# Cache copies move into later turns of a feed-forward, squares ahead of the sample outputs, and two gated products ahead of a weight cut

## The chip, the cores and the metric

The kernel runs on one core of one Trainium2 chip. The metric is the device time of one execution in microseconds; the median of several executions is compared.

## The reference

One inference step of a two-layer decoder trunk: attention and then a SwiGLU feed-forward, retention and then a second feed-forward. It runs for a prompt of 1024 tokens and for 8 sample tokens with the same float32 weights. Besides the two activations it returns the caches, which for the samples are the old cache shifted by one row with the new row appended.

```python
def rmsnorm(x, g):
    xf = x.astype(jnp.float32)
    y = xf * lax.rsqrt(jnp.mean(xf * xf, axis=-1, keepdims=True) + EPS)
    return (y * g.astype(jnp.float32)).astype(x.dtype)

def swiglu(h, w_gate, w_up, w_down):
    return (jax.nn.silu(h @ w_gate) * (h @ w_up)) @ w_down

# mixer_a_sample, for each head group g
    cat = jnp.concatenate([buf, jnp.stack([k[:, :, g], v[:, :, g]], axis=2).astype(buf.dtype)], axis=1)
    new_bufs.append(cat[:, T:])
# mixer_a_prompt
    rows.append(jnp.stack([k[:, :, g], v[:, :, g]], axis=2)[:, S - keep:])

# reference, for each of the two layers i
    xp = xp + yp
    xs = xs + ys
    xp = xp + swiglu(rmsnorm(xp, ffn_norm[i]), f_w_gate[i], f_w_up[i], f_w_down[i])
    xs = xs + swiglu(rmsnorm(xs, ffn_norm[i]), f_w_gate[i], f_w_up[i], f_w_down[i])
```

## The kernel before

The residual stays in SBUF, transposed, with 1032 tokens in the free dimension. Every float32 product is made of three passes over a high and a low part: ScalarE writes the high part of an operand, VectorE subtracts to get the low one, and TensorE multiplies. A feed-forward runs its 11 blocks of 256 hidden columns twice, first for the upper half of the tokens (`h=1`) and then for the lower (`h=0`), so it has 22 turns; a turn takes a gate, an up and a down block of 1 MB each through three `raw` slots that GpSimd loads (L550) when the slot is free. The first turn of each half uses plain block products (`plain_turn`, L1690), the others seven products of summed blocks (L1660), whose summed weights GpSimd makes (`combinations`, L569 to L574); the down projection is L1420, and VectorE adds its results into the residual (L2280). `f_prod` counts finished products, 14 a turn. Between attention and the first feed-forward stands the attention's out projection (L1420 too), while ScalarE squares the finished residual columns (L1097), GpSimd adds the squares up (L559, L562) and TensorE sums them over partitions (L1391). The SP queue issues the cache copies, DRAM to DRAM, as soon as it has issued the last loads of the attention (L797, L802, L803). Every engine works in its program's order, waits on semaphores included.

Of the kernel before, what the change touches and what calls it, by code (L numbers as in the profile page):

```python
# [35 lines left out]
ACT = mybir.ActivationFunctionType  # L36
# [4 lines left out]
KC = D // P  # L41
NS, NP = 8, 1024
# [12 lines left out]
NB = 6  # L55
# [6 lines left out]
J_WO = J_QKV + G * QKV_J  # L62
# [36 lines left out]
PRODS, DOWNS = 14, 2 * KC  # L99
# [19 lines left out]
def drain(j, i=0, per=0):  # L119

    return i * (per // NB) + (j // NB + 2)
# [71 lines left out]
def trunk(nc, x, w, c, kv_cache, state_in, y, kv_p, kv_s, ret_p, ret_s, scratch):  # L193
# [3 lines left out]
    def sb(name, shape, dt=F32, scope=None):  # L197
        return (scope or ctx).enter_context(nc.sbuf_tensor(name, shape, dt))

    def sem(name):  # L200
        return ctx.enter_context(nc.semaphore(name))
# [25 lines left out]
    oH = sb("oH", [P, 4, T], F32R, top)  # L227
# [54 lines left out]
    aHF = sb("aHF", [P, 6, KH * GW], scope=A)  # L282
    aF = sb("aF", [P, 6, KH * GW], scope=A)
    w_gate_f = sb("w_gate_f", [P, 7, 2, BW], scope=A)
    A.close()
    sq1 = aHF[:, 2, :].rearrange("p (b t) -> p b t", b=2)
    acc1 = aHF[:, 3, :]
    rr1 = aHF[:, 5, 0:2 * GW].rearrange("p (g t) -> p g t", g=2)
    w_ops, w_ops_f = (w_gate, w_up), (w_gate_f, w_up_f)

# [81 lines left out]
    ps = ctx.enter_context(nc.psum_tensor("ps", [P, 8, 512], F32))  # L372
# [6 lines left out]
    drained = [sem(f"drained{b}") for b in range(NB)]  # L379
# [15 lines left out]
    f_prod, f_down, f_drain = sem("f_prod"), sem("f_down"), sem("f_drain")  # L395
# [13 lines left out]
    c_max, c_step, cm_done, cw_exp, co_ready, co_turned, o_hi, o_lo = (sem(n) for n in ("c_max", "c_step", "cm_done", "cw_exp", "co_ready", "co_turned", "o_hi", "o_lo"))  # L409
# [4 lines left out]
    b_scored, b_turned, b_step, b_exp, b_pturned, b_masked, b_pv, b_diag, b_out = (  # L414
        sem(n) for n in ("b_scored", "b_turned", "b_step", "b_exp", "b_pturned", "b_masked", "b_pv",
                         "b_diag", "b_out"))
# [40 lines left out]
    def ffn_round(n):  # L457

        return (U_FFN0 if n == 1 else U_FFN1) // SLOTS

    def squares_before(e):

        return KC * e if e < 2 else KC * (e + TG)
# [13 lines left out]
    def stat(n, h):  # L477

        return (n - 1) + (1 - h)
# [40 lines left out]
    with nc.Block() as block:  # L520
# [152 lines left out]
        def _(sp):  # L673
# [32 lines left out]
            for n in range(TILES):  # L706
                pp, m, b = n // MT, M_ORDER[n % MT], n % QB
# [86 lines left out]
                bv_load(m)  # L794

            for g in range(G):
                sp.dma_start(kv_s[g][:, 0:kv_s[g].shape[1] - 1, :], kv_cache[g][:, 1:, :]).then_inc(copied, 16)  # L797

            for g in range(G):
                n = kv_p[g].shape[0]  # L800
                for s in range(2):
                    sp.dma_start(kv_p[g][:, s, :], qkv_dram[g, 1 + s, T - n:T, :]).then_inc(copied, 16)  # L802
                    sp.dma_start(kv_s[g][:, kv_s[g].shape[1] - 1, s * AW:(s + 1) * AW], qkv_dram[g, 1 + s, 0:NS, :]).then_inc(copied, 16)  # L803
# [121 lines left out]
        def _(act):  # L925
# [55 lines left out]
            for n in range(TILES):  # L981
                pp, m, b = n // MT, M_ORDER[n % MT], n % NB
# [8 lines left out]
                if pp % 3 < 2:  # L991
                    k = qk_tiles % 2
# [90 lines left out]
            act.wait_ge(co_turned, NP // P)  # L1083
            cols = slice(NS + C_ORDER[-1] * P, NS + (C_ORDER[-1] + 1) * P)
            act.activation(oH[:, :, cols], ps[:, 6, :].rearrange("p (c t) -> p c t", c=4), ACT.Copy).then_inc(o_hi, 1)
            act.wait_ge(b_out, 1)
            act.activation(oH[:, :, 0:NS], ps[:, 7, 0:4 * NS].rearrange("p (c t) -> p c t", c=4), ACT.Copy).then_inc(o_hi, 1)

            def f_squares(n, h, sq_, j0=None):

                before, cols, wide = squares_before(stat(n, h)), slice(HALF0[h], HALF0[h] + 2 * HALF_W[h]), 2 * HALF_W[h]
                for k in range(KC):
                    if j0 is not None:
                        act.wait_ge(drained[(j0 + KC + k) % NB], drain(j0 + KC + k))
                    if k >= 2:
                        act.wait_ge(sq_used, before + max(2, k - 1))
                    act.activation(sq_[:, k % 2, 0:wide], xT[:, k, cols], ACT.Square).then_inc(sq_ready, 1)  # L1097

            def rest_square(n, k):

                before, cols = squares_before(stat(n, 0)), slice(HALF0[0], HALF0[0] + 2 * HALF_W[0])
                out = acc2[:, 0:2 * HALF_W[0]] if k == 0 else rr2[:, :, :].rearrange("p g t -> p (g t)")
                if k >= 2:
                    act.wait_ge(sq_used, before + k)
                act.activation(out, xT[:, k, cols], ACT.Square).then_inc(sq_ready, 1)
# [135 lines left out]
            def ffn(n, j0, last):  # L1241

                r0, n0 = ffn_round(n), ffn_turn0(n)
                r1, n1 = r0 + FG, n0 + FG
                if n == 1:
                    act.wait_ge(b_pv, 1)
                cut_whole(0, r0, 0)
                f_squares(n, 1, sq1, j0)
                f_roots(n, 1, rr1, (6, 7))
                part_hi(n, 1, 0, n0)  # L1250
                part_hi(n, 1, 1, n0)
                act.wait_ge(job_done, j0 + 2 * KC + 6)
                cut_whole(1, r0, 0)
                plain_turn(n, 1, r0, n0)
                for i in range(1, FG):
                    ffn_turn(1, r0, n0, i, second=i == 1, root=(n, i - KC) if KC <= i < KC + 2 else None, square=(n, i) if i < KC else None,
                             next_lead=n if i == FG - 1 else None)
                plain_turn(n, 0, r1, n1)
                ffn_turn(0, r1, n1, 1, second=True)
                with act.Fori(2, FG - 1) as i:  # L1260
                    ffn_turn(0, r1, n1, i)
                ffn_turn(0, r1, n1, FG - 1, final=True)
                last_turn_rest(0, r1, n1)
# [614 lines left out]
        def _(dve):  # L1878
# [74 lines left out]
            for n in range(TILES):  # L1953
                pp, m, b = n // MT, M_ORDER[n % MT], n % NB
# [14 lines left out]
                k, heads = qk_tiles % 2, 2 if m == 0 else H  # L1969
# [218 lines left out]
            def a_lo(n, h, s):  # L2188

                dve.wait_ge(h_hi, parts_before(stat(n, h)) + 5 + s)  # L2190
                dve.wait_ge(f_prep, preps(n, h, SUM4))
                hi, lo = a_parts(h, SUM_Q[s])
                tt(lo, a_sum(h, SUM_Q[s]), hi, ALU.subtract).then_inc(h_lo, 1)
# [14 lines left out]
            def cut_combined(u, r0, i):  # L2208

                dve.wait_ge(hi_ready[u], at(1, 1, i, r0))  # L2210
                wv = w_ops[u]
                tt(wv[:, 3:7, 1, :], w_ops_f[u][:, 3:7, 1, :], wv[:, 3:7, 0, :], ALU.subtract).then_inc(lo_ready[u], 1)
# [38 lines left out]
            def plain_gated(h, n0, i, x):  # L2251

                width = HALF_W[h]
                dve.wait_ge(f_act, at(ACTS, PLAIN_SILU[x], i, n0))
                dve.wait_ge(f_prod, at(PRODS, 7 + (1, 7, 3, 2)[x], i, n0))
                tt(ut[:, x, 0:width], ps[:, PLAIN_BANK[x], 0:width], gt[:, x, 0:width], ALU.mult).then_inc(f_post, 1 if x else 11)  # L2256
# [12 lines left out]
            def hidden_lo(h, n0, i, count, x, f, g):  # L2269

                width = HALF_W[h]
                dve.wait_ge(f_act, at(ACTS, count, i, n0))
                tt(hidL[:, f, g, 0:width], ut[:, x, 0:width], hidH[:, f, g, 0:width], ALU.subtract).then_inc(hid_ready, 1)
# [8 lines left out]
            def plain_turn(n, h, r0, n0):  # L2282

                if not h:
                    hidden_lo(1, n0 - 1, 0, 11, 1, 1, 1)
                    hidden_lo(1, n0 - 1, 0, 12, 2, 0, 1)
                    part_lo(n, h, 1)
                    scaled(n, h, 2, rr2, n0 - FG)
                    scaled(n, h, 3, rr2, n0 - FG)
                    released(dve, n0 - FG, 6)  # L2290
                    part_lo(n, h, 2)
                    part_lo(n, h, 3)
                    cut_down(2, r0 - 1, 0)
                    cut_whole(1, r0, 0)
                    first_sum(n, h)
                    f_drains(1, n0 - 1, 0, 0, range(KC))
                second_sum(n, h)
                third_sum(n, h)
                fourth_sum(n, h)
                cut_plain(0, n0 + 1, 0)  # L2300
                cut_combined(0, r0 + 1, 0)
                a_lo(n, h, 0)
                a_lo(n, h, 1)
                plain_gated(h, n0, 0, 0)
                plain_gated(h, n0, 0, 3)
                hidden_lo(h, n0, 0, HIDDEN[0], 0, 0, 0)
                hidden_lo(h, n0, 0, HIDDEN[1], 3, 1, 0)
                plain_gated(h, n0, 0, 2)
                plain_gated(h, n0, 0, 1)
                if not h:  # L2310
                    f_drains(1, n0 - 1, 0, 1, range(4))
                a_lo(n, h, 2)
                if not h:
                    f_drains(1, n0 - 1, 0, 1, range(4, KC))
                a_lo(n, h, 3)
# [394 lines left out]
```

## Time and profile before

| | us |
|---|---|
| median of 3 executions | 3141.06 (3131.3 to 3141.91) |
| profiled execution, its own time | 3136.87 |
| its span in the profile | 3135.2 |
| TensorE busy | 3009.1 (96% of the span) |
| VectorE busy | 1979.8 (63%) |
| ScalarE busy | 1202.0 (38%) |
| GpSimd busy | 716.8 (23%) |
| granted TensorE clock, mean | 0.984 of full speed |

| part of the chain that ended last | share of the span |
|---|---|
| TensorE | 82% |
| VectorE | 5% |
| DMA | 5% |
| ScalarE | 2% |
| GpSimd | 1% |

TensorE is busy nearly all the time, so a change is worth what it takes from TensorE's idle time or adds to it. The waits view names for each idle stretch the instruction that ended it: "PE ps L1391 <- POOL aHF L562" says that the matmul of line 1391 stood still until GpSimd's instruction of line 562 was done.

### The profile page before, as it was taken

The numbers are of one execution on the slowest core, as the hardware profiler recorded it, in microseconds if no ns is written. First come the engines' busy times: TensorE is split into PE (matmuls) and PEld (weight loads), VectorE is DVE, ScalarE is ACT, GpSimd is POOL, SyncE is SP. The second block draws the span as 40 slices with busy tenths as digits, with TensorE's granted clock in tenths as the row PEclk, the third lists the DMA queues.
The fourth block names the chain that finished last, engine by engine and source line by source line (L and its number), as shares of the span: only waits on it lengthen the run. The fifth ranks groups of instructions, "written<-read, shape, count | busy, mean of one in ns | idle before, by whom it ended". The sixth has DMA issues, their size and how long they took to land.

```text
span 3135.2 us, 59256 instructions
## 1 busy us (share of the span) xinstructions
PE 3009.1 (96%) x22638; PEld 2802.1 (89%) x22638; DVE 1979.8 (63%) x3811; ACT 1202.0 (38%) x2650; POOL 716.8 (23%) x643
## 2 busy tenths in 40 slices
PE   9999999877999999997999999999999999999999
PEld 7877878756999999997898989888889999999999
DVE  6564736566777887777331313167667877787776
ACT  6343436634343433334122221345434443443432
POOL 0000001003444244443000000011112544324441
PEclk9999999978999999999999999999999999999999
DMA  6222256576323232222223132286763222232221
GB/s 231 94 95 90 80 178 186 149 266 256 138 94 108 82 108 94 106 95 86 87 86 115 58 130 96 99 275 203 232 196 116 108 94 107 92 122 98 98 103 67
DMA packets 162522, 400.83 MB, mean 128 GB/s; under 512 B 19792, under 2 KB 72176, under 8 KB 137960
## 3 DMA queue, kind: packets, MB, share of 16 engines
q1 hardware_dynamic: 134984, 200.20, 19.0%
q0 software_dynamic: 27360, 198.19, 17.9%
q8 instruction: 119, 1.95, 0.3%
q14 instruction: 59, 0.48, 0.0%
HBM read 324.37 MB, written 101.76 MB: 136 GB/s over the span
## 4 chain that ended last, share of the span: by engine, by line
PE 82%; DVE 5%; DMA 5%; ACT 2%; SPq 2%; issue 2%; POOL 1%; DVEq 0%; ACTq 0%; POOLq 0%
PE ps L1420 33%; PE ps L1660 25%; PE ps L1442 18%; DMA ret_s<-zS 2%; PE ps L1558 1%; PE ps L1690 1%; DMA raw<-in_w 1%; PE ps L1433 1%; DMA chunk<-g_cols 1%; PE ps L1519 1%; PE ps L1837 1%; PE ps L1537 1%; PE ps L1832 0%; DVE sc L2004 0%; ACT sc L1031 0%
## 5 line engine op out<-in xcount | busy, mean ns | idle before, releaser
L1420 PE MATMUL ps<-hidH,wHL 128*128 128x260 f32 (+1 forms) x2816 | 521.2, 283 | 22.0 <-DVE xT L2280 16.5
L1442 PE MATMUL ps<-wHL,hH 128*128 128x512 f32 x1664 | 525.7, 397 | 3.9 <-DVE qn L1974 2.5
L1420 PEld LDWEIGHTS ps<-hidH,wHL 128*128 128x128 f32 x2816 | 440.1, 189 | 24.2 <-DVE xT L2280 18.4
L1420 PE MATMUL ps<-hidL,wHL 128*128 128x256 f32 (+1 forms) x1408 | 396.9, 282 | 0.0
L1442 PEld LDWEIGHTS ps<-wHL,hH 128*128 128x128 f32 x1664 | 310.5, 188 | 84.2 <-issue 10.4
L1420 PE MATMUL ps<-hH,wHL 128*128 128x344 f32 x1536 | 368.5, 322 | 13.2 <-DVE hL L1890 11.3
L2280 DVE TENSOR_TENSOR xT<-ps,xT 128x260 f32<-128x260 f32 (+1 forms) x704 | 275.9, 419 | 88.3 <-PE ps L1420 85.7
L1442 PE MATMUL ps<-wHL,hL 128*128 128x512 f32 x832 | 329.5, 396 | 0.0
L1884 DVE TENSOR_TENSOR wHL<-raw,wHL 128x2048 fp32r<-128x2048 f32 x55 | 126.4, 2298 | 312.3 <-ACT wHL L932 312.1
L550 POOL DMA_DIRECT2D raw<-in_w x144 | 80.2, 557 | 939.0 <-DVE wHL L2217 340.5
L1420 PEld LDWEIGHTS ps<-hH,wHL 128*128 128x128 f32 x1536 | 267.5, 189 | 16.6 <-issue 12.1
L1660 PE MATMUL ps<-aH,w_gate 128*128 128x256 f32 (+1 forms) x1920 | 268.7, 282 | 7.8 <-DVE ut L2256 7.4
L1660 PE MATMUL ps<-aH,w_up 128*128 128x256 f32 (+1 forms) x1920 | 269.2, 282 | 1.1 <-DVE u L2224 1.1
L1420 PEld LDWEIGHTS ps<-hidL,wHL 128*128 128x128 f32 x1408 | 265.3, 188 | 0.0
L1660 PEld LDWEIGHTS ps<-aH,w_gate 128*128 128x128 f32 x1920 | 246.0, 189 | 8.8 <-issue 8.4
L1660 PEld LDWEIGHTS ps<-aH,w_up 128*128 128x128 f32 x1920 | 246.6, 188 | 2.2 <-DVE u L2224 2.0
L1420 PE MATMUL ps<-hL,wHL 128*128 128x344 f32 x768 | 246.3, 321 | 0.0
L932 ACT ACTIVATE wHL<-raw 128x2048 fp32r<-128x2048 f32 x56 | 106.9, 1908 | 292.5 <-PE ps L1420 209.1
L1153 ACT ACTIVATE hidH<-ut 128x260 fp32r<-128x260 f32 (+1 forms) x176 | 68.2, 415 | 348.8 <-DVE ut L2267 324.7
L1442 PEld LDWEIGHTS ps<-wHL,hL 128*128 128x128 f32 x832 | 156.3, 188 | 37.0
L1420 PE MATMUL ps<-yH,wHL 128*128 128x344 f32 x768 | 185.2, 322 | 0.0
L1660 PE MATMUL ps<-aL,w_up 128*128 128x256 f32 (+1 forms) x960 | 153.7, 282 | 0.0
(293 smaller groups left out, 5856.5 us busy)
## 6 DMA issues: line engine op xcount, KB each, us to landing
raw<-in_w POOLq DMA_DIRECT2D x188, 1024.0 KB, 5.1
qkv_rows<-ot SPq DMA_DIRECT2D x72, 256.0 KB, 2.0
zS<-in_state_in SPq DMA_DIRECT2D x32, 512.0 KB, 4.7
ret_s<-zS SPq DMA_DIRECT2D x32, 512.0 KB, 5.1
kv_s<-in_cache SPq DMA_DIRECT2D x2, 8160.0 KB
qkv<-qkv_rows SPq DMA_DIRECT2D x48, 256.0 KB, 4.3
g_cols<-rw SPq DMA_DIRECT2D x48, 172.0 KB, 2.4
v_rows<-rw SPq DMA_DIRECT2D x32, 256.0 KB, 2.1
```

The lines of the kernel that those rows point to most:

```text
L550: pool.dma_start(raw[:, s, :], w[bass.ds(r * SLOTS + ((before - again) * SLOTS + s), 1)].rearrange("a p n -> (a p) n"))\
L932: act.activation(wH[:, s, :], raw[:, s, :], ACT.Copy).then_inc(hi_ready[s], 1)
L1153: act.activation(hidH[:, f, g, 0:HALF_W[h]], ut[:, x, 0:HALF_W[h]], ACT.Copy).then_inc(f_act, 1)
L1420: mm = pe.matmul(out, lhs[k][a], rhs[k][b], start=(k == 0 and q == 0), stop=(k == n - 1 and q == 2))
L1433: mm = pe.matmul(ps[32 * j:32 * j + NS, b, 0:P], xs[:, kc, :], raw[:, s, kc % 4 * AW + j * P:kc % 4 * AW + (j + 1) * P], start=(kc == 0), ...
L1442: mm = pe.matmul(ps[:, b, :], x_[:, kc, c0:c0 + P], w_[:, s, kc % 4 * AW:(kc % 4 + 1) * AW], start=(kc == 0 and q == 0), stop=(kc == KC - ...
L1519: mm = pe.matmul(ps[:, 2 + x // 2, (x % 2) * 256 + hf * P:(x % 2) * 256 + (hf + 1) * P], aq[rows, x % 4, :], ak[rows, (f + 1 + hf) % 2, x ...
L1537: mm = pe.transpose(ps[:, 6 + n % 2, (x % 2) * 256 + hf * P:(x % 2) * 256 + (hf + 1) * P], sc[:, a % 2, x, hf * P:(hf + 1) * P], ident[:, :])
L1558: mm = pe.matmul(ps[:, 2, x * DH:(x + 1) * DH], pt[:, x, hf, :], qkv[:, unit_slot(a - 1 + hf), 2, hd * DH:(hd + 1) * DH], start=(hf == hal ...
L1660: mm = pe.matmul(out, wv[:, W_OP[q], a, kc * P:(kc + 1) * P], parts[b][:, kc, :], start=(P_FRESH[q] and kc == 0 and n == 0), stop=(kc == K ...
L1884: tt(wL[:, s, :], raw[:, s, :], wH[:, s, :], ALU.subtract).then_inc(lo_ready[s], 1)
L2280: tt(out, ps[:, 4 + d % 4, 0:HALF_W[h]], out, ALU.add).then_inc(f_drain, 1)
```

## The change

There are three parts. The copy of the old sample cache of group g is issued only when `f_prod` shows that 2, 5 or 8 turns of the first feed-forward are done, and the copies of the new rows at 12, 13 and 14 turns. ScalarE makes the first four of the eight squares of the upper half before it waits for the sample outputs (`b_out`) and makes the first weight cut; for that the buffers of the squares and of their sum move by one slot. In the first turn of the upper half, of both feed-forwards, VectorE makes two gated products before the low part of the combined gate weights and the first low part of the summed activations, and the second low part comes after the other two gated products. No arithmetic is added or left out.

```diff
-    sq1 = aHF[:, 2, :].rearrange("p (b t) -> p b t", b=2)
-    acc1 = aHF[:, 3, :]
+    sq1 = aHF[:, 3, :].rearrange("p (b t) -> p b t", b=2)
+    acc1 = aHF[:, 4, :]
...
             for g in range(G):
+                sp.wait_ge(f_prod, PRODS * (2 + 3 * g))
                 sp.dma_start(kv_s[g][:, 0:kv_s[g].shape[1] - 1, :], kv_cache[g][:, 1:, :]).then_inc(copied, 16)
 
             for g in range(G):
                 n = kv_p[g].shape[0]
+                sp.wait_ge(f_prod, PRODS * (12 + g))
                 for s in range(2):
                     sp.dma_start(kv_p[g][:, s, :], qkv_dram[g, 1 + s, T - n:T, :]).then_inc(copied, 16)
...
-            act.wait_ge(b_out, 1)
-            act.activation(oH[:, :, 0:NS], ps[:, 7, 0:4 * NS].rearrange("p (c t) -> p c t", c=4), ACT.Copy).then_inc(o_hi, 1)
-
-            def f_squares(n, h, sq_, j0=None):
+            def f_squares(n, h, sq_, j0, ks):
...
+            f_squares(1, 1, sq1, J_WO, range(KC // 2))
+            act.wait_ge(b_out, 1)
+            act.activation(oH[:, :, 0:NS], ps[:, 7, 0:4 * NS].rearrange("p (c t) -> p c t", c=4), ACT.Copy).then_inc(o_hi, 1)
...
-                f_squares(n, 1, sq1, j0)
+                f_squares(n, 1, sq1, j0, range(KC // 2 if n == 1 else 0, KC))
...
                 cut_plain(0, n0 + 1, 0)
-                cut_combined(0, r0 + 1, 0)
-                a_lo(n, h, 0)
-                a_lo(n, h, 1)
+                if not h:
+                    cut_combined(0, r0 + 1, 0)
+                    a_lo(n, h, 0)
+                    a_lo(n, h, 1)
                 plain_gated(h, n0, 0, 0)
                 plain_gated(h, n0, 0, 3)
+                if h:
+                    cut_combined(0, r0 + 1, 0)
+                    a_lo(n, h, 0)
                 hidden_lo(h, n0, 0, HIDDEN[0], 0, 0, 0)
                 hidden_lo(h, n0, 0, HIDDEN[1], 3, 1, 0)
                 plain_gated(h, n0, 0, 2)
                 plain_gated(h, n0, 0, 1)
+                if h:
+                    a_lo(n, h, 1)
```

## Rows read from the trace of the kernel before

**Rows 1.** Waits of TensorE over the span: total us, times, longest us.

```profile
PE ps L1420 <- DVE xT L2280: 16.5, 7, 12.9
...
PE ps L1391 <- POOL aHF L562: 7.4, 1, 7.4
PE ps L1660 <- DVE ut L2256: 7.4, 2, 4.8
```

**Rows 2.** Weight loads of L550, 560 to 900 us: who waited, and landing times.

```profile
  POOL w_up_f L569: 14.5, 1
...
DMA to landing us min/median/max: 4.9/5.1/29.3
```

**Rows 3.** Windows: us, busy us (count) by engine, PEclk, DMA share, GB/s.

```profile
700.00:720.00 20.00, 12.59 (x65) 11.94 (x64) 7.13 (x10) 8.19 (x12) 10.77 (x8) 0.74 0.57 236
...
760.00:780.00 20.00, 7.83 (x67) 7.62 (x65) 10.19 (x7) 4.28 (x5) 12.81 (x9) 0.76 0.68 259
...
800.00:830.00 30.00, 30.00 (x256) 30.00 (x255) 23.69 (x38) 12.32 (x16) 13.70 (x12) 1.00 0.29 106
```

More of the change, by code:

```diff
@@ L1085, in _ @@
             act.activation(oH[:, :, cols], ps[:, 6, :].rearrange("p (c t) -> p c t", c=4), ACT.Copy).then_inc(o_hi, 1)
-            act.wait_ge(b_out, 1)
-            act.activation(oH[:, :, 0:NS], ps[:, 7, 0:4 * NS].rearrange("p (c t) -> p c t", c=4), ACT.Copy).then_inc(o_hi, 1)
-            def f_squares(n, h, sq_, j0=None):
+            def f_squares(n, h, sq_, j0, ks):
                 before, cols, wide = squares_before(stat(n, h)), slice(HALF0[h], HALF0[h] + 2 * HALF_W[h]), 2 * HALF_W[h]
-                for k in range(KC):
-                    if j0 is not None:
-                        act.wait_ge(drained[(j0 + KC + k) % NB], drain(j0 + KC + k))
+                for k in ks:
+                    act.wait_ge(drained[(j0 + KC + k) % NB], drain(j0 + KC + k))
                     if k >= 2:
```

## The prediction

> TensorE bounds the kernel; where the change acts it stands still for four stretches, and each part of the change aims at some of them.
>
> The longest is 12.9 us: the down projection waits for VectorE to drain it [rows 1], VectorE is held by the cut of the up weights, and these wait in GpSimd 14.5 us for a load that takes 29.3 us to land instead of 5.1 [rows 2], because the cache copies fill the queues (259 GB/s against 106 later [rows 3]). Without the copies the load lands before it is needed, so about 12.9 us go.
>
> The sum over squares waits 7.4 us for GpSimd's chain of additions [rows 1]. ScalarE idles before the sample outputs, so the chain can start some 6 us or more earlier; I take 7 us.
>
> The gated products hold the next turn 7.4 us in two places, 4.8 of it in the second feed-forward [rows 1]. With them ahead of the combined cut, the bank is free sooner; one later product still waits for the last gated product, so I take 6 to 7 us of both.
>
> After the two long stalls the granted clock averages 0.74 and 0.76 of full speed [rows 3]; shorter idle time gives perhaps 3 us back. Gains: 12.9 + 7 + 6.5 + 3, about 29 us.
>
> The cost: the copies do not vanish. The two of 8160 KB each last over one turn of 31 us at about 200 GB/s, by estimate 40 us, and the up load issued inside one lands late again. A turn in steady state tolerates a landing of some 18 us by my estimate; with 22 to 29 us it stalls 4 to 10 us. The 4064 KB copy and the small ones should fit. I charge 7 us for one late landing in each long copy's span, or about 10 us in all, since the second may escape partly. Net gain 19 to 20 us.
>
> The strongest way to the other side: each copy delays loads of two turns and every one stalls as long as the 12.9 us of today, three or more times, so that the copies cost over 40 us against 29 us of gain, and the kernel takes about 3155 us.
>
> I predict 3121 us, in a range of 3104 to 3135. Chances: faster by over 0.5% 0.68, within 0.5% 0.26, slower 0.06.

## The result and the profile after

The changed kernel takes 3147.58 us (median of 14 executions, 3144.08 to 3151.72), the kernel before 3139.34 us beside it. The ratio is 1.0031, with a 95% interval of 1.0024 to 1.0038: slower by 8.2 us between the medians, and by 8 to 12 us by the interval, against a forecast of 3121 us. The profiled execution has a span of 3148.1 us (3135.2 before). Both were single executions, and the two traces lie 12.9 us apart, some microseconds more than the medians.

First the waits of TensorE in the changed kernel over the whole span, the view of [rows 1]: who waited for what, total us, times, longest us. The change moved line numbers by 2 (L1420 is now L1422, L1660 is L1662, L1391 is L1393).

```profile
PE ps L1422 <- DVE xT L2282: 23.3, 8, 10.5
...
PE ps L1662 <- issue: 7.3, 2, 4.2
...
PE ps L1662 <- DVE gt L2238: 3.7, 2, 2.0
...
PE ps L1393 <- POOL aHF L562: 2.5, 1, 2.5
```

The single wait of 12.9 us of [rows 1] has become two, in total 19.6 us of these 23.3. The wait for the sum of squares shrank from 7.4 to 2.5 us. The 7.4 us for the gated products are now 7.3 us that stand under "issue". Where the two new long waits lie and what they hang on is in the waits of all engines from 880 to 1050 us:

```profile
POOL w_up_f L569 <- DMA raw<-in_w: 38.3, 2, 19.2
...
PE ps L1422 <- DVE xT L2282: 19.6, 2, 10.5
```

TensorE's own timeline has both places. In each it stands still twice (start us, us, engine, line, what, idle before and its releaser), 1.73 + 10.52 = 12.2 us in the first and 1.98 + 9.10 = 11.1 us in the second:

```profile
917.76 1.21 PE L1662 MATMUL ps<-s4H,w_gate 128*128 128x256 f32 x8 [1.73 <-DVE gt L2238]
...
932.81 0.58 PE L1422 MATMUL ps<-hidH,wHL 128*128 128x256 f32 x1 [10.52 <-DVE xT L2282]
...
1027.94 1.21 PE L1662 MATMUL ps<-s4H,w_gate 128*128 128x256 f32 x8 [1.98 <-DVE gt L2238]
...
1041.58 0.58 PE L1422 MATMUL ps<-hidH,wHL 128*128 128x256 f32 x1 [9.10 <-DVE xT L2282]
```

The weight loads (L550) of the first of these two places, issued from 880 to 900 us, the view of [rows 2]:

```profile
L550 POOL DMA_DIRECT2D raw<-in_w x3: 530/576/576, 883.1 to 898.0; - x3
...
  POOL w_up_f L569: 19.2, 1
  ACT w_up L1140: 4.3, 1
  ACT wHL L1150: 2.7, 1
...
DMA to landing us min/median/max: 23.4/26.2/29.6
```

Taken one by one, these are the down block of the turn, issued at 883.1 us and landed after 29.6 us, the up block, issued at 892.8 us and landed after 26.2 us, and a third load, landed after 23.4 us, for which nothing waited. The late down block holds ScalarE and then VectorE and is behind the short wait of 1.73 us; the late up block is behind the long one.

And the windows of the same place, the view of [rows 3] (us, busy us by engine, PEclk, DMA share, GB/s):

```profile
880.00:900.00 20.00, 20.00 (x171) 20.00 (x171) 17.39 (x23) 9.56 (x12) 9.46 (x8) 1.00 0.66 263
900.00:920.00 20.00, 18.27 (x155) 18.06 (x154) 9.93 (x21) 4.40 (x6) 0.96 (x1) 1.00 0.53 220
920.00:940.00 20.00, 9.48 (x61) 9.27 (x60) 12.24 (x13) 7.69 (x10) 13.57 (x10) 0.66 0.30 106
```

It is the picture of 760 to 780 us before, later in time: loads that land after 23 to 30 us, TensorE idle for more than half of a window, and a lower granted clock after the idle time. The 0.66 is an average over both of the clock's levels: finer windows give 0.50, that is 1.2 GHz, from 932 to 936 us, just after the wait of 10.5 us, and 1.00, that is 2.4 GHz, again from 940 us.

What each place costs is read from the pace of the turns. GpSimd starts the sums of the up weights (L569) once in each turn; three of these starts in the changed kernel, around the first long copy (start us, us, engine, line, what, idle before and its releaser):

```profile
870.59 1.29 POOL L569 TENSOR_TENSOR w_up_f<-raw 128x512 f32<-128x512 f32 x1 [2.02 <-PE ps L1662]
...
919.04 1.31 POOL L569 TENSOR_TENSOR w_up_f<-raw 128x512 f32<-128x512 f32 x1 [19.19 <-DMA raw<-in_w]
...
948.23 1.29 POOL L569 TENSOR_TENSOR w_up_f<-raw 128x512 f32<-128x512 f32 x1 [2.28 <-PE ps L1662]
```

The same starts in both traces, with their difference:

| point in the first feed-forward | before, us | after, us | after minus before |
|---|---|---|---|
| gate sums after the first turn | 740.69 | 734.03 | -6.7 |
| up sums, turn 2 | 795.36 | 776.66 | -18.7 |
| up sums, turn 5 (first long copy issued) | 889.28 | 870.59 | -18.7 |
| up sums, turn 6 | 920.59 | 919.04 | -1.6 |
| up sums, turn 8 (second long copy issued) | 983.20 | 979.54 | -3.7 |
| up sums, turn 9 | 1015.49 | 1027.83 | +12.3 |
| up sums, turn 10 | 1047.78 | 1058.19 | +10.4 |

The late turn that went gave 12.0 us (-18.7 against -6.7). The two that came cost 15.0 us (-18.7 to -3.7) and 14.1 us (-3.7 to +10.4). The short copy of 4064 KB, issued at turn 2, cost nothing: the differences stay at -18.7. The up block of that turn was issued at 798.8 us, 22 us after the copy, and landed after 6.1 us, so the copy was past by then. Each long copy, too, was issued 22 us ahead of an up block (870.5 and 892.8 us, 979.5 and 1001.7 us), but it was still running. The difference stays at +10.4 through the turns 12 to 14, where the copies of the new rows run, so these cost nothing either.

### The profile page after: what moved, and what is told of

The parts are those of the page before. It is cut to its first block, busy times and chain, and to the rows that moved or that the text cites. A ratio compares the mean times of both kernels' runs of the same rounds, so it can differ in the third digit from the quotient of the medians.

```text
span 3148.1 us, 59256 instructions
## 1 busy us (share of the span) xinstructions
PE 3014.0 (96%) x22638; PEld 2806.8 (89%) x22638; DVE 1987.2 (63%) x3811; ACT 1203.3 (38%) x2650; POOL 721.2 (23%) x643
## 4 chain that ended last, share of the span: by engine, by line
PE 81%; DMA 6%; DVE 5%; ACT 2%; SPq 2%; issue 2%; POOL 2%; DVEq 0%; ACTq 0%; POOLq 0%
PE ps L1422 33%; PE ps L1662 23%; PE ps L1444 18%; DMA raw<-in_w 2%; DMA ret_s<-zS 1%; PE ps L1692 1%; PE ps L1560 1%; DMA chunk<-g_cols 1%; PE ps L1435 1%; PE ps L1839 1%; SPq L703 1%; ACT sc L1033 1%; PE ps L1834 0%; PE ps L1539 0%; PE ps L1521 0%
## 5 line engine op out<-in xcount | busy, mean ns | idle before, releaser
L1422 PE MATMUL ps<-hidH,wHL 128*128 128x260 f32 (+1 forms) x2816 | 525.9, 284 | 28.7 <-DVE xT L2282 23.3
L1422 PEld LDWEIGHTS ps<-hidH,wHL 128*128 128x128 f32 x2816 | 443.9, 190 | 31.2 <-DVE xT L2282 25.3
L1422 PE MATMUL ps<-hidL,wHL 128*128 128x256 f32 (+1 forms) x1408 | 399.1, 283 | 0.0
L1422 PE MATMUL ps<-hH,wHL 128*128 128x344 f32 x1536 | 368.6, 322 | 12.8 <-DVE hL L1892 11.2
L550 POOL DMA_DIRECT2D raw<-in_w x144 | 80.3, 558 | 933.3 <-DVE wHL L2219 332.3
L1422 PEld LDWEIGHTS ps<-hH,wHL 128*128 128x128 f32 x1536 | 267.5, 189 | 16.2 <-issue 11.8
L1662 PE MATMUL ps<-aH,w_gate 128*128 128x256 f32 (+1 forms) x1920 | 270.6, 284 | 8.1 <-issue 7.3
L1662 PE MATMUL ps<-aH,w_up 128*128 128x256 f32 (+1 forms) x1920 | 269.2, 282 | 1.1 <-DVE u L2226 1.1
L1422 PEld LDWEIGHTS ps<-hidL,wHL 128*128 128x128 f32 x1408 | 267.6, 190 | 0.0
L1662 PEld LDWEIGHTS ps<-aH,w_gate 128*128 128x128 f32 x1920 | 248.0, 190 | 8.8 <-issue 8.8
L1662 PEld LDWEIGHTS ps<-aH,w_up 128*128 128x128 f32 x1920 | 246.6, 188 | 2.2 <-DVE u L2226 2.0
L1422 PE MATMUL ps<-hL,wHL 128*128 128x344 f32 x768 | 246.3, 321 | 0.0
L1422 PE MATMUL ps<-yH,wHL 128*128 128x344 f32 x768 | 185.2, 322 | 0.0
L1662 PE MATMUL ps<-aL,w_up 128*128 128x256 f32 (+1 forms) x960 | 153.7, 282 | 0.0
```

Of the source, the lines that this page charges most:

```text
L550: pool.dma_start(raw[:, s, :], w[bass.ds(r * SLOTS + ((before - again) * SLOTS + s), 1)].rearrange("a p n -> (a p) n"))\
L1422: mm = pe.matmul(out, lhs[k][a], rhs[k][b], start=(k == 0 and q == 0), stop=(k == n - 1 and q == 2))
L1662: mm = pe.matmul(out, wv[:, W_OP[q], a, kc * P:(kc + 1) * P], parts[b][:, kc, :], start=(P_FRESH[q] and kc == 0 and n == 0), stop=(kc == K ...
```

## Why a load is late beside a long copy

The DMA view of the changed kernel from 781 to 788 us, while the short copy runs and no load does (share of 16 engines):

```profile
DMA packets 25, 1.58 MB, mean 225 GB/s; under 512 B 0, under 2 KB 0, under 8 KB 0
...
q1 hardware_dynamic: 24, 1.56, 51.7%
```

## The experiments

All four were timed beside the kernel before, which took 3138.52 us there. Two take the change apart, two keep it whole and change only the shape of the copies.

### The waits of the cache copies alone

```diff
             for g in range(G):
+                sp.wait_ge(f_prod, PRODS * (2 + 3 * g))
                 sp.dma_start(kv_s[g][:, 0:kv_s[g].shape[1] - 1, :], kv_cache[g][:, 1:, :]).then_inc(copied, 16)
...
                 n = kv_p[g].shape[0]
+                sp.wait_ge(f_prod, PRODS * (12 + g))
```

> The kernel before with the waits of the cache copies alone; the squares and the gated products stay where they were. Theory A (the moved long copies make an up weight load land late, twice): in the two traces the two late turns cost 15.0 and 14.1 us net and the late turn at the start of the feed-forward, which goes, cost 12.0; so this kernel is slower than before by 29.1 - 12.0 = 17 us, about 3156 us. Rival B (the loss comes from the new orders of ScalarE and VectorE, the copies are neutral or gain): at or below the time before, 3139 us or less.

Measured: 3155.5 us, ratio 1.0059 (1.0042 to 1.0076), 17.0 us over the kernel before between the medians (13 to 24 us by the interval, from 4 executions). Its waits of TensorE, and those of GpSimd from 700 to 1130 us, show the two late loads, with the waits of the squares and of the gated products still there:

```profile
PE ps L1422 <- DVE xT L2282: 21.7, 8, 10.4
...
PE ps L1662 <- DVE ut L2258: 8.3, 2, 4.8
PE ps L1393 <- POOL aHF L562: 7.4, 1, 7.4
```

```profile
POOL w_up_f L569 <- DMA raw<-in_w: 39.0, 2, 19.6
```

Theory A holds, B falls: the copies' waits alone make the kernel slower. In the trace of this run the starts of the up sums show the same two steps, 15.1 and 14.3 us, and no other in the first feed-forward after turn 2.

### The two orders alone

```diff
-                sp.wait_ge(f_prod, PRODS * (2 + 3 * g))
...
-                sp.wait_ge(f_prod, PRODS * (12 + g))
```

(taken from the changed kernel)

> The changed kernel with the waits of the cache copies taken out; the squares and the gated products stay in their new places. Theory A: the two new orders gain the 5 to 6 us of the squares and about 2 us of the gated products, and the late turn at the start of the first feed-forward is back with its 12 us; about 3132 us, faster than before by 7 us. Rival B: slower than before, 3145 us or more.

Measured: 3129.74 us, ratio 0.9974 (0.9965 to 0.9984), 8.8 us faster than before (5 to 11 us by the interval), so B falls here too. Its waits of TensorE have the long one of the start back:

```profile
PE ps L1420 <- DVE xT L2280: 15.9, 7, 12.2
```

With the run above the sum closes: 17.0 - 8.8 = 8.2 us, and the whole change measured 8.2 us. Each of the two parts is known only to a few microseconds, so that it comes out to the tenth is luck; that the sign and the size fit is not.

### The same copies with the row outermost

```diff
             for g in range(G):
                 sp.wait_ge(f_prod, PRODS * (2 + 3 * g))
-                sp.dma_start(kv_s[g][:, 0:kv_s[g].shape[1] - 1, :], kv_cache[g][:, 1:, :]).then_inc(copied, 16)
+                order = "b r n -> r b n" if g else "b r n -> b r n"
+                sp.dma_start(kv_s[g][:, 0:kv_s[g].shape[1] - 1, :].rearrange(order), kv_cache[g][:, 1:, :].rearrange(order)).then_inc(copied, 16)
```

> The changed kernel, the same bytes at the same turns, but the two long copies have the row as their outer dimension: 255 x 8 pieces of 4 KB instead of 8 x 16 pieces of 65280 B. Theory A1 (a load's packet waits behind a copy's packet of 65280 B, which takes 2.4 us, on each DMA engine that the copy uses): packets of 4 KB take 0.16 us, so the load lands within about 10 us, no turn is late, and the 29 us go: about 3118 us. Rival A2 (the load is late because the copy's bytes share the bandwidth in those turns, whatever their packets): the late turns stay, 3140 to 3148 us.

Measured: 3117.88 us (3117.1 to 3124.36), ratio 0.9946 (0.9929 to 0.9962), 20.6 us faster than before (12 to 22 us by the interval, from 4 executions). Beside the 8.2 us that the change lost, this is a difference of about 29 us. The forecast of 3118 us was met more closely than the run can tell, since one of its four executions took 3124.36 us. The wait of TensorE for the residual is down to the small ones, and the three loads issued from 884 to 905 us inside the first long copy land in 9 to 11 us:

```profile
PE ps L1423 <- DVE xT L2283: 3.7, 6, 1.0
```

```profile
DMA to landing us min/median/max: 9.0/9.3/10.5
```

Its windows from 880 us, against those of the changed kernel above:

```profile
880.00:900.00 20.00, 20.00 (x171) 20.00 (x170) 16.19 (x21) 11.50 (x14) 7.63 (x6) 1.00 0.96 333
900.00:920.00 20.00, 20.00 (x172) 20.00 (x171) 15.53 (x28) 7.82 (x11) 7.87 (x7) 1.00 0.50 178
920.00:940.00 20.00, 20.00 (x171) 20.00 (x170) 16.82 (x28) 5.35 (x7) 13.05 (x10) 1.00 0.37 134
```

More bytes a second flow in the first window, 333 GB/s against 263, and TensorE doesn't stop. So it isn't the bandwidth that the copies take: A2 falls. The starts of the up sums say the same: against the kernel before they lie at -16.1 us at turn 5, at -15.8 us at turn 6, and at -16.1 and -16.2 us at the turns 9 and 10, so no turn is late.

A packet of 4 KB took longer than the 0.16 us expected. From 881 to 884 us, with the copy alone, the DMA view gives 0.898 x 16 x 3 / 219 = 0.20 us:

```profile
q1 hardware_dynamic: 219, 0.90, 89.8%
```

What this run alone leaves open is whether small packets or the spread over nearly all engines (share 0.96) is what helps.

### The same copies as column halves

```diff
-                sp.dma_start(kv_s[g][:, 0:kv_s[g].shape[1] - 1, :], kv_cache[g][:, 1:, :]).then_inc(copied, 16)
+                for s in range(2):
+                    cols = slice(s * AW, (s + 1) * AW)
+                    sp.dma_start(kv_s[g][:, 0:kv_s[g].shape[1] - 1, cols], kv_cache[g][:, 1:, cols]).then_inc(copied, 16)
...
-            sp.wait_ge(copied, 16 * (G + 4 * G + TG - 1 + KC))
+            sp.wait_ge(copied, 16 * (2 * G + 4 * G + TG - 1 + KC))
```

> The changed kernel, each old-cache copy made as two copies of column halves: 2 KB pieces, still with the 8 batches as outer dimension, so by the outer dimension on as many DMA engines as before. Theory A1 (packet size): a 2 KB packet takes 0.084 us, the loads land within about 10 us and the late turns go, about 3118 us, as with the rows outermost. Rival A3 (it matters that the copy sits on half of the DMA engines, and the rows-outermost kernel is fast because it spreads them): the late turns stay here, 3140 us or more, while the rows-outermost kernel gains.

Measured: 3122.56 us (3120.51 to 3125.03), ratio 0.9957 (0.994 to 0.9973), 16.0 us faster than before (8 to 19 us by the interval, from 4 executions). The DMA view from 908 to 915 us, inside the first long copy with no load beside it, shows that the copy still fills half of the engines, with packets of 2 KB:

```profile
DMA packets 699, 1.43 MB, mean 205 GB/s; under 512 B 0, under 2 KB 0, under 8 KB 699
...
q1 hardware_dynamic: 699, 1.43, 52.6%
```

The same formula as above gives 0.526 x 16 x 7 / 699 = 0.084 us a packet. The loads from 884 to 905 us land in at most 8.0 us:

```profile
DMA to landing us min/median/max: 7.4/7.8/8.0
```

The late turns are gone with the copy on as few engines as before: the starts of the up sums lie at -16.8 us against the kernel before at turn 5 and at -16.9 us at the turns 9 and 10. So A3 falls and the packet size is the cause.

How a small packet helps is less well known than that it does. The working of the section before would give 8 x 0.20 + 5.1 = 6.7 us for a load beside packets of 4 KB, and 8 x 0.084 + 5.1 = 5.8 us beside 2 KB, by estimate; measured were 9.0 to 10.5 and 7.4 to 8.0 us. Some 2 to 4 us of each load stay unexplained. No run shows the order of packets on one engine.

The 4.7 us between the medians of the two shapes don't speak for the row outermost: the ranges of the executions overlap, and in the traces that kernel is the later one by 0.7 us after the last long copy. It gets ahead only between the first and the second feed-forward, where no such copy runs.

## Why the prediction was wrong

The forecast was 3121 us, a gain of 18 to 20 us made of about 29 us of gains less 10 us for the copies. The kernel became 8.2 us slower. The main cause is the term for the moved copies. A late turn is one in which TensorE stands still because a weight load has landed late, beside a cache copy. The change took away the late turn at the start of the first feed-forward, worth 12.0 us, and made two new ones of 15.0 and 14.1 us, together 29.1 us, where 10 us had been charged. With the copies' waits alone, and nothing else of the change, the kernel took 3155.5 us against 3138.52 us. That is 17.0 us more, and 29.1 less 12.0 is 17.1.

- **The failed step: the price of a late landing.** The prediction said that a turn tolerates a landing of some 18 us, that with 22 to 29 us it stalls 4 to 10 us, and that the second copy may escape in part; it charged 10 us for both. The landing times were right: 23.4 to 29.6 us in the first long copy and 21.9 to 30.8 us in the second, where a load alone takes 5.1 us. The mechanism was right too: GpSimd waits for the up weights, VectorE comes late to its drains behind the cut of these weights, and TensorE waits with its down projection. The size was off, for three reasons. TensorE stood still for 12.2 us in the first of these turns and 11.1 us in the second, with up weights that landed after 26.2 and 26.0 us, so a landing of only about 14 to 15 us would have been tolerated, by estimate from these numbers. The granted clock, of which the charge had nothing, averaged 0.66 and 0.74 in the 20 us windows after the waits, and with it the turns cost 15.0 and 14.1 us. And nothing let the second escape: both long copies were issued 22 us before an up load and were still running then. The profile of the kernel before had the price in it: the wait of 12.9 us at the start of the feed-forward was exactly such a late turn, and two at that price are 25.8 us without any clock.
- **The gain of the vanished late turn** was taken as 12.9 us plus a share of 3 us of clock; in the trace it is 12.0 us net, clock included. In the kernel before, the turn with the late load began its up sums 14.5 us later than in the changed kernel, measured from the gate sums before it, and the next turn took 2.4 us of that back.
- **The squares**, four of which now come ahead of the sample outputs, were taken as 7 us. The sum's wait fell from 7.4 to 2.5 us, 4.9 us: the first square starts at 694.34 instead of 701.25 us, 6.9 us sooner, but the changed kernel's trace is 1.0 us ahead there already (ScalarE's instruction before starts at 692.56 instead of 693.55 us), so the new order gave 5.9 us at the start. A further 1.0 us went on the way to the sum: the fifth square stands behind ScalarE's weight cut (1.91 us), and GpSimd's last four additions then took 7.51 us, where the last six had taken 8.31 us.
- **The gated products**, two of which now come ahead of the cut of the combined gate weights, were taken as 6.5 us and gave about 2. TensorE's idle time there is 7.3 us, where it had been 7.4 us. What changed is its place: the first product of the next turn runs ahead of it, and the second waits for the last gated product. From the end of the up products to the start of that second product it took 7.9 us before and 5.7 us after in the second feed-forward, and 4.5 us both times in the first, where VectorE's two low parts of the hidden values took 2.92 us beside a busy GpSimd and had taken 0.76 us while GpSimd was waiting.
- **The orders together** were right in direction: with the copies left where they were and only the squares and gated products moved, the kernel took 3129.74 us against 3138.52 us, 8.8 us faster. The two terms had been 13.5 us.
- **Why the copies hurt at all** was said as "the copies fill the queues", by the 259 GB/s beside 106. The runs put something else in its place, the packet size. The copies go in packets of 65 KB that take 2.41 us each. With the same bytes at the same turns in 4 KB packets the kernel took 3117.88 us, at 333 GB/s in the stretch where it had been 263. In 2 KB packets, on half of the engines as before, it took 3122.56 us. In neither trace is a turn of the first feed-forward late, so the 29.1 us are gone, and they were not a matter of bandwidth. That each short packet of a load waits for one long packet of the copy is an estimate and not shown by itself: it gives 24 us for the load where 23.4 to 29.6 us were measured, but some 2 to 4 us too little for the small packets.

## What to carry to other kernels

Look at the packets of a background copy before looking for a better moment for it. Here a copy in packets of 65 KB added 17 to 26 us to the landing of an urgent load of 1 MB, and the same bytes at the same turns in packets of 2 or 4 KB added 2 to 5 us. Moving the copy to "quieter" turns only moved the late load, and two places cost more than one. When a cost moves, price it at what the same stall costs in the profile before, the clock after it included, and count how many times the new schedule meets it. When an instruction is moved ahead to free a buffer, look at which buffer the next consumer but one needs: the wait may only step one place on.

## What the runs showed that was not expected

A copy between two DRAM tensors with 8 contiguous batches (the short one) runs at 225 GB/s in 65 KB packets on half of the DMA engines (51.7% busy). The first long one with the row outermost, in 4 KB packets, move at 293 to 365 GB/s together with the loads and keep the engines 94 to 98% busy in the three stretches of 10 us from 878 to 908 us. So the copy as a whole is not slower in small packets, and the urgent load beside it lands in 9 to 11 us instead of 23 to 30. Each engine is a little slower with them: a packet of 65 KB in 2.41 us is 27 GB/s on one engine, one of 4 KB in 0.20 us is 21 GB/s, and one of 2 KB in 0.084 us is 24 GB/s. With the row outermost nearly twice as many engines make up for it. The copy in 2 KB packets stays on half of the engines and moves 205 GB/s instead of 225, and here that costs TensorE nothing.
